# Energies of the later weight matrices from a first reading of them, during the late past and the head of the own part

**Profiler page.** The page is one execution under the profiler, slowest core; times in us unless marked ns, Lnnn a source line. Parts: engine busy times, 40 slices in busy tenths (PEclk is TensorE's granted clock), DMA queues, the critical chain, the costliest instruction groups (busy, mean ns, idle before and its releaser), DMA issues. The chain is left out here.

```text
span 502.9 us, 5885 instructions; the slowest of 8 cores (489.6 to 502.9 us)
## 1 busy us (share of the span) xinstructions
PE 427.1 (85%) x2099; PEld 298.3 (59%) x2099; DVE 335.5 (67%) x533; ACT 245.9 (49%) x423; POOL 145.7 (29%) x158
## 2 busy tenths in 40 slices
PE   0999958799999899889594998999889995399994
PEld 0878846678888678668441473665476763244442
DVE  1825367878745788976837588796787652949552
ACT  3667166478765444321235434536235578387221
POOL 0005000703336232387699800091000133100000
PEclk9999979989999999999987998999899758599999
DMA  7989587786977512040292135062322338000052
GB/s 171 351 269 241 131 243 166 203 243 236 268 239 229 189 42 85 0 168 0 84 87 83 17 60 186 0 94 86 105 45 46 67 116 308 26 1 0 1 171 80
DMA packets 30868, 64.63 MB, mean 129 GB/s; under 512 B 14984, under 2 KB 16680, under 8 KB 29288
## 3 DMA queue, kind: packets, MB, share of 16 engines
q1 hardware_dynamic: 30840, 64.27, 45.6%
HBM read 58.20 MB, written 4.61 MB: 125 GB/s over the span
## 5 line engine op out<-in xcount | busy, mean ns | idle before, releaser
L850 PE MATMUL past_acc<-past_w_hi,past_x_hi 128*128 128x512 f32 x256 | 106.9, 418 | 24.5 <-DVE past_w_lo L711 12.6
L850 PE MATMUL past_acc<-past_w_lo,past_x_hi 128*128 128x512 f32 x256 | 102.5, 400 | 0.0
L850 PE MATMUL past_acc<-past_w_hi,past_x_lo 128*128 128x512 f32 x256 | 102.4, 400 | 0.0
L1193 PE MATMUL own_acc<-all_weights 128*128 128x512 f16 x312 | 76.9, 408 | 5.9 <-PEq L266 5.3
L547 DVE TENSOR_TENSOR past_x_lo<-all_weights,past_x_hi 128x1024 fp32r<-128x1024 f32 x32 | 39.9, 1248 | 51.2 <-ACT past_x_hi L419 51.1
L850 PEld LDWEIGHTS past_acc<-past_w_hi,past_x_hi 128*128 128x128 f32 x256 | 50.0, 195 | 36.4 <-DVE past_x_lo L547 14.0
L1193 PEld LDWEIGHTS own_acc<-all_weights 128*128 128x128 f16 x312 | 32.2, 106 | 46.9 <-issue 16.3
L419 ACT CAST past_x_hi<-all_weights 128x1024 fp32r<-128x1024 f32 x32 | 33.3, 1041 | 50.9 <-DMA all_weights<-in_x_t 30.1
L850 PEld LDWEIGHTS past_acc<-past_w_hi,past_x_lo 128*128 128x128 f32 x256 | 49.6, 194 | 11.0
L850 PEld LDWEIGHTS past_acc<-past_w_lo,past_x_hi 128*128 128x128 f32 x256 | 49.9, 195 | 9.8
L246 ACT ACTIVATE all_weights<-all_weights,all_gain_scaled 128x256 f16<-128x256 f32 x56 | 25.9, 501 | 46.5 <-DVE all_top L234 25.0
(11 more groups left out here) (273 smaller groups left out, 723.3 us busy)
## 6 DMA issues: line engine op xcount, KB each, us to landing
all_weights<-in_x_t SPq DMA_DIRECT2D x32, 512.0 KB, 6.9
all_weights<-in_x_tok SPq DMA_DIRECT2D x32, 512.0 KB, 5.8
all_weights<-in_w SPq DMA_DIRECT2D x7, 1024.0 KB, 7.5
all_weights<-in_w_out SPq DMA_DIRECT2D x1, 2560.0 KB, 8.9
past_u<-in_w SPq DMA_DIRECT2D x4, 512.0 KB, 10.9
past_u<-rows SPq DMA_DIRECT2D x8, 256.0 KB, 9.1
own_cos<-in_x_tok SPq DMA_DIRECT2D x4, 512.0 KB, 7.5
out<-own_sin SPq DMA_DIRECT2D x8, 256.0 KB, 2.1
```

The lines of the kernel that those rows point to most:

```text
L850: last = nc.tensor.matmul(acc[:, t % 3, :], x[:, t % 3, k, :], w[:, k, :], start=m == 0, stop=m == len(steps) - 1)
L1193: last = nc.tensor.matmul(out, w[:, k, c0:c0 + P], x[:, k, :], start=m == 0, stop=m == last_step)
```

**Old kernel.**

| what | value |
|---|---|
| median of 3 runs (lowest to highest) | 503.01 us (502.37 to 503.12) |
| the profiled execution: span of its slowest core (all cores) | 502.9 us (489.6 to 502.9) |
| busy: TensorE, VectorE, ScalarE, GpSimd | 427.1, 335.5, 245.9, 145.7 us |
| one square of 128x1024 on ScalarE in the past (L426) | 1053 ns mean |
| one load of 512 KB (x_t), issue to landing | 6.9 us median |
| past ends, own part begins | about 251 us |
| 205 to 251 us, late past: last four tiles and 16 late pairs | TensorE and VectorE alternate |
| head of the own part, 252 to 273 us: PE, DVE busy, granted clock | 13.8, 11.6 us, 0.83 |
| 299 to 317 us: PE, DVE busy, granted clock | 15.6, 15.1 us, 0.91 |
| 400 to 455 us: PE, DVE, ACT busy, granted clock | 39.5, 28.9, 40.8 us, 0.76 |

**Reference program.**

```python
z = _rmsnorm(h, norm_g[l]) @ w_in[l]                       # (4096, 1024) @ (1024, 2304)
u, g_ssm, q, k, v, g_attn = jnp.split(z, SPLITS, axis=-1)
# S5 branch: 32 groups x 16 channels, 64 complex states, scan over positions
y = jnp.einsum('blgp,ghp->blgh', s_re, c_re) - jnp.einsum('blgp,ghp->blgh', s_im, c_im)
y = jax.nn.gelu(y.reshape(bsz, seq, D_SSM) + d_skip * uf)
y_ssm = y * jax.nn.sigmoid(y @ glu_w + glu_b) * jax.nn.silu(g_ssm)
# attention branch: 8 query heads, 2 key heads, window of 128 = own chunk of 64 and the one before
y_attn = _swa_branch(q, k, v, attn_sinks[l], rel_bias) * jax.nn.silu(g_attn)
h = h + jnp.concatenate([y_ssm, y_attn], axis=-1) @ w_out[l]
return _rmsnorm(h, final_norm_g)
```

**Patch.** The squares of the six later pieces of w_in, of glu_w and of w_out leave the places where the matrices are used. The matrices are instead read a first time, in chunks of 512 KB, only to be squared: twelve chunks (pieces 2 to 7) in the late past, into the two buffers of the token ring, and ten (two of glu_w, eight of w_out) at the head of the own part, into two halves of the gate buffer that is not yet in use. One product spreads the twelve sums and one chain on VectorE makes the scales of six pieces, ahead of the last four late pairs; another product and chain serve the last two matrices. The matrices are read again, as before, for the splits.

```diff
+FIRST_AHEAD = 2
+AHEAD_PIECES = 2 * (len(PIECES) - FIRST_AHEAD)
+GLU_CHUNKS, OUT_CHUNKS = 2, 8
+AHEAD_WEIGHTS = GLU_CHUNKS + OUT_CHUNKS
+PIECE_ROOTS = len(PIECES) - FIRST_AHEAD
+GLU_ROOT, OUT_ROOT = PIECE_ROOTS, PIECE_ROOTS + 1
...
-    def square_piece(self, act, p):
+                                  accum_out=self.energy[:, half:half + 1]).then_inc(self.piece_squared, 1)
...
+    def chunk_ahead(self, n):
+        if n < AHEAD_PIECES:
+            half = n % 2
+            return self.i[f"w{FIRST_AHEAD + n // 2}"][:, half * KT // 2:(half + 1) * KT // 2, :]
+        n -= AHEAD_PIECES
+        if n < GLU_CHUNKS:
+            return self.i["glu_w"][:, 2 * n:2 * n + 2, :]
+        return self.i["w_out"][:, n - GLU_CHUNKS:n - GLU_CHUNKS + 1, :]
+    def load_chunk(self, sp, n, place):
+        chunk = self.chunk_ahead(n)
+        sp.dma_start(place.rearrange("p (k m) -> p k m", k=chunk.shape[1]), chunk).then_inc(
+            self.ahead_loaded[n % 2], 16)
+    def square_chunk(self, act, n, place):
+        act.wait_ge(self.ahead_loaded[n % 2], 16 * (n // 2 + 1))
+        self.nc.scalar.activation(place, place, ACT.Square, accum_out=self.ahead[:, n:n + 1]).then_inc(self.ahead_squared, 1)
+    def spread_ahead(self, pe, first, count, ps):
+        pe.wait_ge(self.ahead_squared, first + count)
+        self.nc.tensor.matmul(ps, self.cst[:, ONES:ONES + P], self.ahead[:, first:first + count], start=True, stop=True).then_inc(
+            self.energy_spread, 1)
+    def roots(self, c, cols):
+        nc, r = self.nc, self.root
+        c.link(nc.vector.tensor_scalar(r[:, 2, cols].bitcast(I32), r[:, 1, cols].bitcast(I32), 0x7F800000, 1,
+                                       ALU.bitwise_and, ALU.logical_shift_right))
+        c.link(nc.vector.tensor_scalar(r[:, 2, cols].bitcast(I32), r[:, 2, cols].bitcast(I32), 0x7F800000, None, ALU.bitwise_and))
+        c.link(nc.vector.tensor_scalar(r[:, 4, cols], r[:, 2, cols], ROOT_UNIT, None, MUL))
+    def scale_pieces(self, v, c, ps):
+        nc, r, cols = self.nc, self.root, slice(0, PIECE_ROOTS)
+        v.wait_ge(self.energy_spread, 2)
+        c.link(nc.vector.tensor_reduce(r[:, 0, cols], ps.rearrange("p (n x) -> p n x", x=2), AX, ADD))
+        c.link(nc.vector.tensor_scalar(r[:, 1, cols], r[:, 0, cols], self.gain_most[:, 2:3], SMALLEST, MUL, ALU.max))
+        self.roots(c, cols)
+        c.link(nc.vector.reciprocal(r[:, 3, cols], r[:, 4, cols]))
+        shape = [P, PIECE_ROOTS, KT]
+        c.link(nc.vector.tensor_tensor(self.gain_scaled[:, FIRST_AHEAD:, :],
+                                       self.par[:, GAIN:GAIN + KT].unsqueeze(1).to_broadcast(shape),
+                                       r[:, 3, cols].unsqueeze(2).to_broadcast(shape), MUL))
+        c.link(nc.vector.tensor_scalar(self.top[:, FIRST_AHEAD:, 4], r[:, 4, cols], 1.0 / X_SCALE, None, MUL))
+        nc.vector.tensor_scalar(self.top[:, 2, 4:5], self.top[:, 2, 4:5], HD ** -0.5, None, MUL).then_inc(self.scale_ready, 1)
+    def scale_weights(self, v, c, ps):
+        nc, r, cols = self.nc, self.root, slice(GLU_ROOT, OUT_ROOT + 1)
+        v.wait_ge(self.energy_spread, 3)
+        c.link(nc.vector.tensor_reduce(r[:, 0, GLU_ROOT:GLU_ROOT + 1], ps[:, 0:GLU_CHUNKS], AX, ADD))
+        c.link(nc.vector.tensor_reduce(r[:, 0, OUT_ROOT:OUT_ROOT + 1], ps[:, GLU_CHUNKS:], AX, ADD))
+        c.link(nc.vector.tensor_scalar(r[:, 1, cols], r[:, 0, cols], SMALLEST, None, ALU.max))
+        self.roots(c, cols)
+        nc.vector.reciprocal(r[:, 3, cols], r[:, 4, cols]).then_inc(self.scale_ready, 1)
...
+        act.wait_ge(self.scale_ready, 1 if p < FIRST_AHEAD else 2)
+        act.wait_ge(self.piece_loaded[p], 16)
...
+            chunk_slot = lambda n: tok[(n + 1) % 2]
+            chunks_loaded_at = {26: (0,), 27: (1,), 28: tuple(range(2, AHEAD_PIECES))}
+            chunks_squared_at = {24: (0,), 25: (1, 2), 26: (3, 4), 27: (5, 6), 28: (7, 8, 9), 29: (10, 11)}
...
+                def load_ahead(n):
+                    if n == 0:
+                        sp.wait_ge(squared, ALL)
+                    elif n == 1:
+                        sp.wait_ge(r_done, 2)
+                    else:
+                        sp.wait_ge(self.ahead_squared, n - 1)
+                    self.load_chunk(sp, n, chunk_slot(n))
...
+                    for n in chunks_loaded_at.get(t, ()):
+                        load_ahead(n)
                 sp.wait_ge(own_lo_ready, PAIRS + 1)
-                sp.wait_ge(r_done, 2)
                 self.load_piece(sp, 2)
+                sp.wait_ge(self.ahead_squared, AHEAD_PIECES)
                 self.load_piece(sp, 3)
...
                     for n in squares_at(t):
                         square(n)
+                    for n in chunks_squared_at.get(t, ()):
+                        self.square_chunk(act, n, chunk_slot(n))
...
                 for n in range(2, ND):
                     late(n)
+                    if n == 3 * ND // 4 - 1:
+                        self.scale_pieces(v, c, t_ps[:, 0:AHEAD_PIECES])
...
                     late_pairs(o, 1)
+                    if o == 2:
+                        self.spread_ahead(pe, 0, AHEAD_PIECES, t_ps[:, 0:AHEAD_PIECES])
...
-    def scale_weights(self, v, c, weights, nth, ps):
-        nc = self.nc
-        t = [weights[4][:, x:x + 1] for x in range(5)]
-        v.wait_ge(self.w_all_ready, nth + 1)
-        c.link(nc.vector.tensor_scalar(t[1], ps, SMALLEST, None, ALU.max))
-        c.link(nc.vector.tensor_scalar(t[2].bitcast(I32), t[1].bitcast(I32), 0x7F800000, 1, ALU.bitwise_and,
-                                       ALU.logical_shift_right))
-        c.link(nc.vector.tensor_scalar(t[2].bitcast(I32), t[2].bitcast(I32), 0x7F800000, None, ALU.bitwise_and))
-        c.link(nc.vector.tensor_scalar(t[4], t[2], ROOT_UNIT, None, MUL))
-        nc.vector.reciprocal(t[3], t[4]).then_inc(self.w_scale_ready, 1)
...
+            later_slot = lambda n: self.gate_ssm[:, 2 * (n % 2):2 * (n % 2) + 2, :].rearrange("p a t -> p (a t)")
...
+                def load_later(n):
+                    if n >= 2:
+                        sp.wait_ge(self.ahead_squared, AHEAD_PIECES + n - 1)
+                    self.load_chunk(sp, AHEAD_PIECES + n, later_slot(n))
...
+                load_later(0)
+                load_later(1)
                 for p in (4, 5):
                     sp.wait_ge(proj_done, last_use(p - 3) + 1)
                     self.load_piece(sp, p)
                     if p == 4:
+                        load_later(2)
+                        load_later(3)
                         sp.wait_ge(line_ready, 1)
...
+                        load_later(4)
+                        load_later(5)
+                for n in range(6, AHEAD_WEIGHTS):
+                    load_later(n)
...
                 project(0)
-                self.spread_energy(pe, 2, top_ps)
                 project(1)
                 pe.wait_ge(small_loaded, 48)
                 nc.tensor.matmul(y_ps[0:HEADS, 0, 0:LINE], table[:, :], hot[:, :], start=True, stop=True).then_inc(line_done, 1)
-                self.spread_energy(pe, 3, top_ps)
                 project(2)
                 project(3)
                 mix_state()
-                self.spread_energy(pe, 4, top_ps)
                 for n in range(4, 8):
                     project(n)
-                self.spread_energy(pe, 5, top_ps)
                 project(8)
                 for n in range(GROUPS // 4):
                     tap(n)
                 for n in range(GROUPS // 4):
                     turn_drive(n)
-                self.spread_energy(pe, 6, top_ps)
                 project(9)
                 drive_quarter(0)
+                self.spread_ahead(pe, AHEAD_PIECES, AHEAD_WEIGHTS, later_ps)
                 project(10)
                 drive_quarter(1)
                 turn(0)
                 project(11)
...
-                pe.wait_ge(moved, 12)
-                self.spread_energy(pe, 7, last_top_ps)
...
-                self.spread_weights(pe, glu_weights, 1, 2, glu_top_ps)
...
-                self.spread_weights(pe, out_weights, 3, 4, out_top_ps)
...
-                self.square_piece(act, 2)
+                def square_later(n):
+                    self.square_chunk(act, AHEAD_PIECES + n, later_slot(n))
                 self.piece_hi(act, 2)
                 move(0)
-                self.square_piece(act, 3)
+                square_later(0)
                 move(1)
                 self.piece_hi(act, 3)
+                square_later(1)
+                square_later(2)
                 move(2)
-                self.square_piece(act, 4)
+                square_later(3)
                 move(3)
                 self.piece_hi(act, 4)
+                square_later(4)
                 move(4)
+                square_later(5)
                 move(5)
-                self.square_piece(act, 5)
+                square_later(6)
                 move(6)
-                self.piece_hi(act, 5)
+                square_later(7)
```

(114 more changed lines are left out.)

32 lines of the change are left out of this document (11 added, 21 removed).

**Outcome.** The kernel now needs 1.2% more time.

The changed kernel took 509.15 us (median of 14 runs, 504.02 to 534.17), the kernel before 503.06 us (14 runs, 497.11 to 509.13): ratio 1.0115, 95% interval 1.0072 to 1.0159. It is slower by about 1%, and the forecast was 494.0 us. In some executions of either kernel the cores of one die have a lower granted clock and take longer; the ratios leave these out, the medians count them. The profiled execution took 504.02 us, the lowest of the 14; its slowest core spans 502.2 us, so its span alone hides the loss.

A forecast was written before the change was run, and what follows sets the result against it. The own part was taken as bound by hand-overs between TensorE, ScalarE and VectorE, the late past by TensorE and VectorE alternating with little slack. Sum: 503.0 + 5 - 0.5 - 4.7 - 8.8 = 494.0 us, range 484.5 to 503.5 us.

The forecast's parts named there:

- The head of the own part: Head of the own part: squares of pieces 2 and 5 no longer awaited, new waits eat nearly all; 0.5 us won.
- Behind the head: Further on in the own part: chain of piece 6 and squares and chain of piece 7 leave the path; 4.7 us won.
- The late past: Late past: 3 us from ScalarE held up by chunks, 2 us from the chain of six scales; ends 5 us later.
- The tail: Tail: squares of glu_w and w_out go, and 4 us of VectorE's wait behind a spreading product; together 8.8 us won.
- The doubt that came nearest: Past and own-part head: late chunks stall ScalarE, both lose 8 us against 13.5 gained, 505.5 us; chance of slower 0.19.

**Why the prediction was wrong.**

The forecast was 494.0 us, faster; the kernel takes 509.15 us instead of 503.06 us, slower, and outside the range of 484.5 to 503.5 us.

**Main cause.** At the head of the own part ScalarE squares ten chunks of glu_w and w_out between the moves that free TensorE's accumulators, and it waits for their loads: 17.5 to 21.7 us for chunks of w_out on the eight cores of the profiled execution. With the same loads sent to a buffer that nobody reads, and ScalarE summing data already there in the same places of its program, the kernel on one and the same chip took 497.48 us instead of 508.46 us, and the stretch to the first copy of the taps 58.8 us instead of 69.9 us. The Trainium skill, page Perfetto Trace Analysis, section "Tensor Engine Instruction (MATMUL, LD_WEIGHTS)", says that ScalarE, VectorE and GpSimd are strict FIFO. The trace agrees: the accumulator of k lay finished from about 283.8 us, and its move ran at 298.70 us, right behind a square that had waited 8.40 us.

**The head of the own part: the failed step.** It was reckoned that the new waits "eat nearly all" of what the removed squares and chains give, with 0.5 us won. Measured: 4.6 us lost. Neither side of that balance was given a size. With the pieces of w_in alone summed ahead (and the hi half of piece 5 back ahead of two moves) the stretch fell from 66.2 to 54.8 us, so 11.4 us were there to win, and what was put in for glu_w and w_out took 16.0 us. The forecast had the fifth chunk held behind the bias transfers (SyncE did send it at 293.5 us) but stopped there. What follows is serial: a square lets SyncE send the next chunk but one, which takes 4 to 8 us (4.10, 4.85 and 7.55 us in the chain), and the last of them goes out at 306.4 us, together with the 1 MB of piece 6. Only behind the last square come two moves and the hi half of piece 5, at 317.6 us, and VectorE waits 13.6 us for it, as its timeline shows:

```profile
318.23 0.88 DVE L314 SCALAR_TENSOR_TENSOR all_weights<-all_weights,all_gain_scaled 128x256 f16<-128x256 f32 x2 [13.62 <-ACT all_weights L306]
```

TensorE computes the first 16 products of the taps from 315.05 us on and then waits for VectorE's copy too.

**The clock behind the waits, put at nothing.** Granted clock of TensorE in four windows of the changed kernel (window, length, busy, clock, DMA share, GB/s):

```profile
296.00:303.00 7.00, 3.49 (x44) 0.50 0.95 342
303.00:309.50 6.50, 6.50 (x30) 0.80 0.67 217
309.50:315.00 5.50, 5.50 (x27) 1.00 0.80 249
...
322.00:326.00 4.00, 3.07 (x15) 0.50 0.00 0
```

After the idle time of 10.38 us it is at 0.50 (1.2 GHz) and then comes back to 1.00 (2.4 GHz). The last 24 products of the halo (the positions just ahead of the own ones) take 2.77 us, where the same products took 1.53 us before the change. The same happens at the taps. Timeline of TensorE, changed, then two rows of the kernel before (the halo's products on core 3, the taps on core 4):

```profile
322.93 7.11 PE L1278 MATMUL own_y_ps<-own_ca,all_bb 128*16 128x128 f32 x48 [5.96 <-DVE own_mixed L1668]
```

```profile
300.06 1.53 PE L1188 MATMUL own_acc<-all_weights,all_halo 128*64 128x128 f16 x24
...
310.22 5.56 PE L1212 MATMUL own_y_ps<-own_ca,all_bb 128*16 128x128 f32 x48 [1.36 <-DVE own_mixed L1609]
```

Behind waits of 4.3 to 6.4 us the last 48 products of the taps take 7.1 to 8.4 us on the eight cores, where they took 5.56 us on the three cores before whose 48 products stand apart. Core by core this excess, 1.5 to 2.8 us, is what the stretch behind the first copy of the taps lost (median 14.8 to 16.7 us). It does not hang on the chunks of w_out alone: with the pieces alone summed ahead the stretch is still 16.3 us on six of eight cores, behind a wait of 2.77 us. A wait of TensorE cost more than its length.

**Behind the head, credited too much.** 4.7 us were forecast for the chain of piece 6, with its operation of 1.98 us, and for the squares and chain of piece 7. The stretch from the state to the first sine, in which piece 6 is split, went from 15.6 to 15.2 us only. Timelines of VectorE and GpSimd in the changed kernel, then in the kernel before:

```profile
339.22 8.19 DVE L314 SCALAR_TENSOR_TENSOR all_weights<-all_weights,all_gain_scaled 128x256 f16<-128x256 f32 x3
347.58 0.88 DVE L314 SCALAR_TENSOR_TENSOR all_weights<-all_weights,all_gain_scaled 128x256 f16<-128x256 f32 x2 [0.18 <-ACT all_weights L306]
...
337.99 4.00 POOL L1914 TENSOR_TENSOR own_cos<-all_small,all_cst 128x2080 f32<-128x2080 f32 x1
342.07 4.65 POOL L1915 TENSOR_TENSOR own_sin<-own_sin,own_cos 128x2080 f32<-128x2080 f32 x1
```

```profile
336.89 4.55 DVE L254 SCALAR_TENSOR_TENSOR all_weights<-all_weights,all_gain_scaled 128x256 f16<-128x256 f32 x2 [0.70 <-ACT all_weights L246]
...
336.18 4.58 POOL L1859 TENSOR_TENSOR own_sin<-own_sin,own_cos 128x2080 f32<-128x2080 f32 x1
```

With the chain gone, VectorE began the lo half of piece 6 3.6 us sooner behind the state. But the first rows of it take long while GpSimd works on the angles (three rows 8.19 us, before two rows 4.55 us), and about 0.5 us each once it is done. They end 0.7 us behind GpSimd's last instruction in both kernels, and GpSimd's end lies 8.2 us behind the start of the state's reduction in both. So GpSimd's end set the stretch, with the chain or without it. The operation of 1.98 us, too, ended (336.1 us) as GpSimd's instruction before did, so it was most likely the same wait under another name. That GpSimd holds VectorE up is read from these times; no run isolated it. The Trainium skill, page SBUF — State Buffer, section "SBUF: two separate sides", calls the port pair of the two an exclusive lock, held for a whole instruction, also between a GpSimd instruction that reads SBUF and a VectorE operation with two inputs in SBUF. The lo half has two such inputs, and the trace agrees: one by one, its first two rows in the changed kernel take 3.06 and 4.81 us, and each ends 0.3 us behind the end of one of GpSimd's instructions.

**The late past: right.** The reckoning was 3 us for TensorE's wait on a ScalarE held up by chunks, and 2 us of chain; measured 5.3 us (66.6 us instead of 61.3 us). With ten of the twelve chunks not loaded 3.1 us of loss remain, so the waits for those ten are 2.2 us; the chain is 1.9 us. The remaining 1.2 us are ScalarE's squares or its wait for the two chunks still loaded; no run separates these.

**The tail: close.** 8.8 us were forecast for the squares of glu_w and w_out and for VectorE's wait behind a spreading product, and some of the 4.7 us for piece 7. The medians of the two stretches from the first sine to the output projection fell by 5.3 and 4.3 us, together 9.6 us. The first of them mixes two kinds of cores; among the shorter ones it fell from about 64.7 to 60.8 us, which makes 8.2 us together. The squares of 1.9 and 2.9 us are gone, and VectorE no longer waits 9.7 us for a product that stood behind others in TensorE's program.

**The doubt that came nearest.** The forecast named as its strongest doubt that chunks land late and ScalarE stalls, in the past and at the head: 8 us lost in each, 13.5 us gained, 505.5 us. That is the mechanism that was found; measured were 5.3 and 4.6 us lost, 1.9 us more behind the head, and 10.0 us gained.

**What stays open.** By stretches the forecast missed 5.1 us at the head, 1.9 us behind it, 3.5 us of the 13.5 us gained further on, and 0.3 us in the past: 10.8 of the 15 us between forecast and time. The other 4.3 us are those by which the medians of the runs (6.1 us) exceed the stretches of the profiled executions (1.8 us); both profiled executions of the changed kernel were the fastest of their series. On the chip of the comparison with the spare buffer, over the four executions of each kernel that its ratio is taken from, the cores of the changed kernel have a mean span of 501.1 us at a mean granted clock of 0.919, those of the kernel before 495.9 us at 0.933. A lower clock after longer idle times would fit; it was not tested.

**What to carry to other kernels.**

Work moved ahead must not put a wait for a load into the program of an engine that frees another's buffers: there it costs what it holds up, not what it takes. Ask where each load stands in the issuing queue, and follow the ring round: load, use, permission for the next load, up to the last one. An operation that is slow beside a busy GpSimd need not be a cost that goes away when it is removed; the next operation beside GpSimd can inherit the wait, as it did here. And before a stretch is called won, look whether an idle TensorE comes back at a lower granted clock.

**What the runs showed that was not expected.**

The stretch from the first sine to the first GELU is either about 60.8 us or about 66.6 us in the changed kernel, on 6 and on 2 of its 8 cores, with the same instructions. The kernel before has the two kinds as well: 64.5 to 64.8 us on four cores, 67.4 to 69.8 us on the other four. Windows of one core of either kind, core 3 and then core 0 (window, length, busy, clock, DMA share, GB/s):

```profile
380.00:390.00 10.00, 9.96 (x40) 0.57 0.25 51
390.00:400.00 10.00, 10.00 (x42) 0.75 0.36 79
```

```profile
384.00:394.00 10.00, 10.00 (x65) 0.91 0.32 60
394.00:404.00 10.00, 10.00 (x77) 1.00 0.26 66
```

TensorE is fully busy in all four, and still one core was granted 0.57 where the other had 0.91. In the 10 us before, TensorE was busy alike on both (8.09 and 7.95 us). The cause was not looked for. One such dip is 6 us, as much as the whole change, and the metric is the slowest of eight cores. A change of one per cent is better read from stretches over all cores than from one span, and where the cores are of two kinds, kind by kind.
